# First attention: the first map's scale moved from the combination into the matrix that turns the probabilities

### What is the reference?

```python
s = jnp.einsum('bqhpd,bkhpd->bphqk', qi, k).astype(jnp.float32) * scale + bias
p = jax.nn.softmax(s, axis=-1)
w = p[:, 0] - lam * p[:, 1]
return jnp.einsum('bhqk,bkhd->bqhd', w.astype(v.dtype), v)
```

### Which lines change?

The second map is no longer scaled in place. VectorE forms the ratio of the two scales (second inverse times minus lambda times the first sum, one column) and writes the identity scaled by the first inverse, 128x128, to a new place in SBUF (`turner`, two buffers). One combination then adds ratio times the second map to the first. The turns multiply by the scaled identity with ordinary matmuls in place of transposes. BUSY goes from 3 to 1.

```diff
-BUSY = 3
+BUSY = 1
...
+        turner = at(13312, 2, P)
...
                     for j in range(a["k1"](q) - a["k0"](q)):
+                        if kind == "diff":
+                            last = mm(bank[6 + b][:, P * j:P * j + P], S[4 + u % 2][:, P * j:P * j + P], turner[:, u % 2, :],
+                                      start=j == 0, stop=True, skip_group_check=True)
+                            continue
                         last = pe.transpose(bank[6 + b][:, P * j:P * j + P], S[4 + u % 2][:, P * j:P * j + P], ident)
...
-                    step(dve.reciprocal(inv, sums))
+                    own[0] += 1
+                    dve.reciprocal(inv, sums).then_inc(dve_step, 1)
                     p0 = p_place(kind, u, 0, n0)
                     if kind == "diff":
                         p1 = p_place(kind, u, 1, n0)
-                        step(dve.tensor_scalar(p1, p1, inv[:, 1:2], small[:, 6:7], ALU.mult, ALU.mult))
-                        dve.scalar_tensor_tensor(out=S[4 + u % 2], in0=p0, scalar=inv[:, 0:1], in1=p1,
+                        ratio = small[:, 41 + u % 2:42 + u % 2]
+                        dve.wait_ge(dve_step, own[0])
+                        step(dve.scalar_tensor_tensor(out=ratio, in0=inv[:, 1:2], scalar=small[:, 6:7], in1=sums[:, 0:1],
+                                                      op0=ALU.mult, op1=ALU.mult))
+                        dve.tensor_scalar(turner[:, u % 2, :], ident, inv[:, 0:1], None, ALU.mult)
+                        dve.scalar_tensor_tensor(out=S[4 + u % 2], in0=p1, scalar=ratio, in1=p0,
                                                  op0=ALU.mult, op1=ALU.add).then_inc(p_ready, 1)
                     else:
+                        dve.wait_ge(dve_step, own[0])
                         dve.tensor_scalar(S[4 + u % 2][:, 0:w], p0[:, 0:w], inv, None, ALU.mult).then_inc(p_ready, 1)
```

### Where does the old version spend its time?

The page is one execution under the profiler, slowest core; times in us unless marked ns, Lnnn a source line. Parts: engine busy times, 40 slices in busy tenths (PEclk is TensorE's granted clock), DMA queues, the critical chain, the costliest instruction groups (busy, mean ns, idle before and its releaser), DMA issues.

```text
span 2677.8 us, 35909 instructions
## 1 busy us (share of the span) xinstructions
PE 2556.7 (95%) x12920; PEld 2148.0 (80%) x12920; DVE 1509.9 (56%) x3240; ACT 704.9 (26%) x1265; POOL 1789.4 (67%) x1315
## 2 busy tenths in 40 slices
PE   6999999999899999999989998999999989999999
PEld 5776778888776676677778898999999878888887
DVE  4547431111453335453558897787788276666665
ACT  2158420000232324423210111111112133333332
POOL 3836667666652252474656577999997678888885
PEclk9989999999998999999999998999999999999999
DMA  6224322222211011131223346899997889999995
GB/s 265 95 80 144 116 79 96 94 106 94 99 64 48 32 67 48 48 111 63 81 103 124 113 162 236 314 344 364 356 343 258 306 336 350 352 350 351 350 350 217
DMA packets 134764, 502.65 MB, mean 188 GB/s; under 512 B 11248, under 2 KB 53872, under 8 KB 103152
## 3 DMA queue, kind: packets, MB, share of 16 engines
q1 hardware_dynamic: 70832, 311.97, 32.0%
q0 software_dynamic: 36864, 134.23, 13.3%
q10 hardware_dynamic: 26944, 54.85, 5.4%
HBM read 448.58 MB, written 52.43 MB: 187 GB/s over the span
## 4 chain that ended last, share of the span: by engine, by line
PE 69%; DVE 9%; POOL 8%; DMA 7%; issue 5%; ACT 2%; ACTq 1%; SPq 0%; DVEq 0%; POOLq 0%
PE banks L576 9%; PE banks L578 9%; PE banks L577 9%; PE banks L901 4%; PE banks L903 4%; PE banks L902 4%; DMA raw<-weights 4%; POOL W_lo L513 3%; PE banks L734 3%; PE banks L986 2%; PE banks L988 2%; PE banks L987 2%; PE banks L961 2%; PE banks L752 2%; PE banks L710 2%
## 5 line engine op out<-in xcount | busy, mean ns | idle before, releaser
L461 POOL TENSOR_TENSOR W_lo<-raw,W_hi 128x512 fp32r<-128x512 f32 x376 | 495.1, 1327 | 0.0
L464 POOL TENSOR_TENSOR beat<-zero 128x1 f32<-128x1 f32 x94 | 19.7, 210 | 565.6 <-PE banks L754 219.6
L901 PE MATMUL banks<-A_hi,W_hi 128*128 128x384 f32 x1024 | 380.3, 371 | 1.3 <-issue 1.1
L903 PE MATMUL banks<-A_hi,W_lo 128*128 128x384 f32 x1024 | 346.5, 338 | 0.0
L902 PE MATMUL banks<-A_lo,W_hi 128*128 128x384 f32 x1024 | 344.8, 337 | 0.0
L436 POOL TENSOR_TENSOR W_lo<-raw,W_hi 128x2048 fp32r<-128x2048 f32 x65 | 299.6, 4609 | 5.2
L576 PE MATMUL banks<-A_hi,W_hi 128*128 128x512 f32 x680 | 267.8, 394 | 4.9 <-issue 4.9
L578 PE MATMUL banks<-A_hi,W_lo 128*128 128x512 f32 x680 | 264.8, 389 | 0.0
L577 PE MATMUL banks<-A_lo,W_hi 128*128 128x512 f32 x680 | 264.6, 389 | 0.0
L456 POOL CAST W_hi<-raw 128x512 fp32r<-128x512 f32 x376 | 249.5, 678 | 0.0
L1974 DVE TENSOR_TENSOR A_lo<-arena,A_hi 128x768 fp32r<-128x768 f32 x64 | 135.4, 2115 | 171.5 <-ACT A_hi L1429 171.3
(11 more groups left out here) (307 smaller groups left out, 6167.4 us busy)
## 6 DMA issues: line engine op xcount, KB each, us to landing
raw<-weights SPq DMA_DIRECT2D x237, 1024.0 KB, 4.8
gelu_dram<-B_plain ACTq DMA_DIRECT2D x64, 384.0 KB, 7.5
gates_dram<-arena ACTq DMA_DIRECT2D x48, 512.0 KB, 9.8
arena<-gelu_dram SPq DMA_DIRECT2D x32, 768.0 KB, 8.6
arena<-gates_dram SPq DMA_DIRECT2D x32, 768.0 KB, 11.3
arena<-weights SPq DMA_DIRECT2D x4, 1024.0 KB, 14.6
X<-x_t SPq DMA_DIRECT2D x1, 2048.0 KB, 12.5
B_plain<-weights SPq DMA_DIRECT2D x2, 1024.0 KB, 18.6
```

What stands on the lines that cost most here:

```text
L461: return pool.tensor_tensor(W_lo[:, j, cols], raw[:, j, cols], W_hi[:, j, cols].bitcast(F32), ALU.subtract)
L901: mm(to, lh, rh, start=k == 0, stop=False)
L903: last = mm(to, ll, rh, start=False, stop=k == KD - 1)
```

### How fast was the old version?

| what | us |
|---|---|
| median of 3 runs (lowest to highest) | 2683.4 (2682.4 to 2685.6) |
| the profiled execution, its own time | 2679.6 |
| its span | 2677.8 |
| PE, ACT, DVE busy in 180 to 200 us | 19.0, 17.6, 16.0 |
| the same, 220 to 240 us | 17.9, 17.9, 15.1 |
| the same, 240 to 260 us | 19.1, 18.3, 16.4 |
| granted clock, share of full, 165 to 180 us | 0.55 |
| granted clock 180 to 200, 200 to 220, 220 to 280 us | 1.00, 0.91, 1.00 |

### What happened to the run time?

New time over old: 1.0098, so slower.

| | before | after |
|---|---|---|
| median of 6 runs each, us | 2681.3 | 2706.6 (2700.2 to 2716.3) |
| ratio to before, 95% interval | | 1.0098 [1.0086, 1.0110] |
| profiled execution, own time, us | 2679.6 | 2707.3 |
| its span | 2677.8 | 2705.5 |
| first score of the attention to first matmul behind it | 162.1 to 289.8: 127.7 | 161.8 to 320.7: 158.9 |

The kernel became slower by 1.0%. The attention alone is 31.2 us longer; the span as a whole is 27.7 us longer, so nothing of the loss lies behind the attention, and 3.5 us of it are regained outside.

A forecast was written before the change was run, and what follows sets the result against it. ScalarE, in other units TensorE, was taken as the bound. Per unit, about 0.4 us off VectorE and 0.49 back on TensorE were put at 0 to 0.1 us gain, under 3 us in all; forecast 2682.5 us, range 2676 to 2690.

The forecast's parts named there:

- the price of what VectorE gets: Per unit of the first attention: 819 ns scaling removed, 0.15 and 0.25 us added, VectorE's chain about 0.4 us shorter.
- is not what ends last: In the first attention ScalarE, in other units TensorE, sets the pace; VectorE's relief brings 0 to 0.1 us per unit.
- The exchange on TensorE: Per attention unit: two fillers fewer, 0.54 us off; turns as four float32 matmuls, 1.09 against 0.60 us, 0.49 on.
- likeliest case: Whole kernel: 1 us less, within an expected gain of under 3 us.
- The clock as the strongest way to slower: First attention units: full clock three units late, one more dip, about 8 us, 2691 us; chance of slower 0.18.

### Why was the prediction wrong?

The prediction was 2682.5 us, within 2676 to 2690, which is no change; the changed kernel took 2706.6 us against 2681.3 (ratio 1.0098), outside that range.

**The main cause of the measured outcome.** The change puts two small VectorE operations into each of 32 units, a one-column ratio and a 128x128 scaled identity, with all tensors that they read in SBUF. When one of them meets one of GpSimd's 4.55 us products, which run beside the attention for another purpose, it lasts until that product ends. Twelve times in the profiled execution this made an operation of 0.22 or 0.29 us last 0.67 to 4.61 us, 29.9 us above their usual length in all, and the attention grew by 31.2 us. That the two figures are so near may be partly chance. With the two operations left in the first two units alone they still stood still for 5.5 us there, and the kernel, at 2679.0 us, was level (VectorE had 0.5 us less in each of the other units). On the other side TensorE fell to half clock beside its waits for VectorE. How the loss divides between the standstills and the clock that fell with them is not shown.

With one operand of each of the two taken from PSUM, and all else left (GpSimd too), the kernel took 2681.7 us, a ratio of 1.0001 [0.9992, 1.0011] to the one before, against 2706.6 us for the change. With GpSimd's products cut from 2048 to 64 columns the changed kernel took 2682.0 us; the same cut gave the kernel before nothing (2679.6 us, ratio 1.0002).

The Trainium skill has the mechanism on the page "SBUF — State Buffer", section "Who interferes with whom": VectorE and GpSimd share a pair of SBUF ports that one instruction holds whole, and against a GpSimd instruction that reads SBUF, as these products do, a VectorE instruction needs it when it has two SBUF inputs or runs in a two-port mode that a `tensor_scalar` from SBUF to SBUF can enter. The traces agree in what stood still: the ratio has two SBUF inputs and the scaled identity is such a `tensor_scalar`, and both stood still up to 4.6 us; with an input in PSUM neither did, nor did the reciprocal, which has one input. The ports themselves are in no trace. The page also says that whoever starts first keeps the pair. In eleven of the twelve cases GpSimd's operation is recorded as started first; in the twelfth the ratio starts at 186.05 us and GpSimd at 186.09, and it was still the ratio that took 4.59 us. GpSimd's mean stayed at 4.55 us (4.58 in the kernel before).

**The step that failed** is the price of what VectorE gets. The prediction counted 0.82 us off VectorE and 0.4 us on, so 0.4 us less per unit; measured, the two new operations cost 1.44 us per unit on the mean, so VectorE got 0.62 us more. The prediction estimated ratio and scaled identity at 0.15 and 0.25 us, from a reciprocal of 163 ns and an operation of 819 ns on 512 columns. Undisturbed they took 0.22 and 0.29 us, which is near enough; their means were 0.89 and 0.55. The estimate was scaled from rows of operations that either read one operand or touched PSUM, and the new ones are of another kind. The groups by line of the kernel before, 165 to 290 us, showed GpSimd busy for 73.2 of 125 us, about 60%, in pieces of 4.58 us, and the prediction did not ask what runs beside the new operations:

```profile
L482 POOL TENSOR_TENSOR raw<-raw,arena 128x2048 f32<-128x2048 f32 x16 | 73.2, 4578 | 71.2 <-DMA raw<-weights 41.1 <-ACT arena L1174 30.1
```

**VectorE "is not what ends last"**, the prediction's other premise, fits the changed kernel without the stalls, where 0.3 us less per unit (0.82 us off, 0.22 and 0.29 on) brought nothing. With the stalls it was false: ScalarE's wait for the turned probabilities rose from 11.1 to 41.9 us, and behind it stood TensorE's wait of 27.5 us for VectorE's combination, which had been 8.1 us.

**The exchange on TensorE**, two fillers against the dearer turns, was sized nearly right. Four float32 matmuls took 1.05 us where four transposes took 0.60, 0.45 us more against 0.49 predicted, and from the start of the fillers to the start of the turns it was 0.34 us with one and had been 0.81 with three, 0.47 us off against 0.54 predicted. Without the stalls there is no measurable change, as the prediction forecast: the variants with GpSimd cut short, with operands in PSUM and with the two operations in two units alone lie at ratios of 1.0004, 1.0001 and 0.9990. The prediction's likeliest case, 1 us less, does not follow from its sum, which makes the chain through VectorE and TensorE 0.09 us longer per unit and TensorE's own work 0.05 us shorter.

**The clock as the strongest way to slower** was the wrong rival, with a mechanism that exists. The prediction feared that with one filler full clock would come three units late and dip once more, and priced this at 8 us. The kernel before with one filler in place of three took 2686.5 us, 0.22% more [0.11, 0.33], at a granted clock of 0.89 over 162 to 325 us against 0.94. Full clock did not come late there (0.60 over 165 to 180 us, against 0.55); the clock dipped later, to 0.83 over 200 to 220 us. In the changed kernel with one operand in PSUM the clock is 0.94 again, with the same single filler. The longer turns are the likely reason: TensorE is busy for 55.0 of the 60 us from 220 to 280 us, against 51.2 in the kernel before with one filler and 55.9 with three. The low clock of the changed kernel, 0.82, came with TensorE's waits for a stalled VectorE. The changed kernel with three fillers again took 2725.5 us, and in its profiled execution, the quickest at 2703.5 us, the attention took 154.4 us at a granted clock of 0.89. The kernel before with one filler had the same 0.89 and an attention of 130.6 us, so the lower clock alone does not account for the loss.

### What carries over to other kernels?

Before a VectorE operation is added to a loop beside GpSimd, look at where its operands lie. In these runs an operation with two inputs in SBUF, even of one column, and a `tensor_scalar` from SBUF to SBUF could cost the rest of the product that GpSimd was running; with one input in PSUM each cost its own time. In the profile this shows as a mean far above the median for one line, and as long instances that end together with a GpSimd operation. Exchanging a 0.82 us operation for two short ones is no gain when the long one was free of that wait and the short ones are not.

### What did the runs show of the hardware?

- A `scalar_tensor_tensor` on one column, all in SBUF, took 0.22 us alone and up to 4.59 us beside a GpSimd product of 4.55 us; with one input in PSUM it took 0.22 us beside the same product. A `tensor_scalar` of 128x128 took 0.29 us from SBUF, up to 4.61 us beside GpSimd, and 0.35 us with its input in PSUM, beside GpSimd or not (0.351 to 0.352 in all 32 units).
- A reciprocal of two columns within SBUF was not delayed by GpSimd (0.16 us at 226.55 us, inside a product that ran from 223.89 to 228.47).
- Four transposes of 128x128 float32 took 0.60 us at full clock, and the same as four float32 matmuls by a scaled identity 1.05 us.
- The changed kernel with three fillers took 2703.5 us in one execution and 2723.5 to 2727.0 in four; no run here explains that.
